# Six value tiles by chunk instead of four, with the prefix sums of squares between the last two tiles

### Which function is being tuned?

```python
h = rmsnorm(x, g_norm)              # x * rsqrt(mean(x*x) + eps) * g
z = jnp.einsum('btd,de->bte', h, w_in)
(cq, ckv_raw, kr, z_a, f_raw, qb_raw, i_raw, ...) = jnp.split(z, ...)
ckv = rmsnorm(ckv_raw, g_kv)        # latents
f = lb + (1 - lb) * sigmoid(f_raw)  # forget gates of the recurrence, 8 heads
# i_raw: the values of the recurrence, 512 wide
S = exp(last) * S + einsum('bshk,bshv->bhkv', kdec, vc)
...
y_prompt = rmsnorm(xp, g_final)
```

### Which lines change?

Six tiles instead of four are accumulated by chunk, each in its own PSUM bank; the nine tiles' banks are listed one by one, and the last three reuse banks 1, 2 and 6. The column sums go to bank 0, and of the row sums only the 136 own tokens' are made beside them. Tile seven follows with no wait. Tile eight waits for the first eviction, then the row sums of the 896 prefix tokens go to banks 3 to 5, after four evictions, and then the last tile. ScalarE takes the roots of the prefix sums ahead of the last eviction.

```diff
--- before.py
+++ after.py
@@ -235,11 +235,13 @@
             eng.wait_ge(s_ohi, k + 1)
             engine.tensor_tensor(ownLow[k % PARTS], ring[k % RING], ownHigh[k % PARTS].bitcast(F32), ALU.subtract)\
                 .then_inc(s_olp if by_pool(k) else s_olv, 1)
-        VALUE_BANK = (3, 4, 5, 6, 7)
-        BY_CHUNK = 4
-        FIRST_TOKENS = 128 * BY_CHUNK
+        BY_CHUNK = 6
+        VALUE_BANK = (2, 3, 4, 5, 6, 7, 1, 2, 6)
+        SUM_BANK = 3
+        FIRST_TILES = 4
+        FIRST_TOKENS = 128 * FIRST_TILES
         ADDED_BY_POOL = DC - 2
-        STAT_BANK = VALUE_BANK[BY_CHUNK]
+        STAT_BANK = 0
         B_LAT, B_KR, B_F = 4, 4 + KVC, 5 + KVC
 
         def wait_slot(eng, b):
@@ -352,17 +354,20 @@
                 weights(5)
                 act.wait_ge(s_stat, 1)
                 nc.scalar.activation(rstdN, bank(STAT_BANK, n=PT + 2), ACT.Sqrt, scale=1.0 / D, bias=epsilon).then_inc(s_root, 1)
-                act.wait_ge(s_stat, 2)
-                for dst, src in ((rstd[:, PRE:T], bank(2, at=PRE - 2 * SPAN, n=OWN)), (rstd[:, 0:SPAN], bank(0, n=SPAN)),
-                                 (rstd[:, SPAN:2 * SPAN], bank(1, n=SPAN)), (rstd[:, 2 * SPAN:PRE], bank(2, n=PRE - 2 * SPAN))):
-                    nc.scalar.activation(dst, src, ACT.Sqrt, scale=1.0 / D, bias=epsilon).then_inc(s_root, 1)
+                nc.scalar.activation(rstd[:, PRE:T], bank(STAT_BANK, at=16, n=OWN), ACT.Sqrt, scale=1.0 / D, bias=epsilon).then_inc(s_root, 1)
                 act.wait_ge(s_inv, 1)
                 act.wait_ge(s_hown, DC)
                 for i in range(PT + 2):
+                    if i == PT + 1:
+                        act.wait_ge(s_stat, 2)
+                        for x in range(3):
+                            n = min(SPAN, PRE - SPAN * x)
+                            nc.scalar.activation(rstd[:, SPAN * x:SPAN * x + n], bank(SUM_BANK + x, n=n), ACT.Sqrt, scale=1.0 / D,
+                                                 bias=epsilon).then_inc(s_root, 1)
                     act.wait_ge(s_vp, i + 1)
                     rows = 128 if i <= PT else NEW
                     dst = vP[:, i, :] if i <= PT else vS[0:NEW, :]
-                    nc.scalar.activation(dst, bank(VALUE_BANK[i % 5], rows), ACT.Copy, scale=rstdN[0:rows, i:i + 1])\
+                    nc.scalar.activation(dst, bank(VALUE_BANK[i], rows), ACT.Copy, scale=rstdN[0:rows, i:i + 1])\
                         .then_inc(s_ve, 1)
                 for b in range(SPLIT, B_LAT + SPLIT):
                     weights(b)
@@ -490,7 +495,7 @@
 
                 def value(i, c, x, w, start, stop):
                     t0 = (128 * i) if i < PT else (PRE + NEW if i == PT else PRE)
-                    return nc.tensor.matmul(bank(VALUE_BANK[i % 5]), x[c][:, t0:t0 + 128], flat(w[:, 4 * c:4 * c + 4, :]),
+                    return nc.tensor.matmul(bank(VALUE_BANK[i]), x[c][:, t0:t0 + 128], flat(w[:, 4 * c:4 * c + 4, :]),
                                             start=start, stop=stop)
                 for c in range(DC):
                     if c:
@@ -499,6 +504,8 @@
                     else:
                         pe.wait_ge(s_fh, 2)
                     for i in range(BY_CHUNK):
+                        if c == 0 and i == FIRST_TILES:
+                            pe.wait_ge(s_hh, 1)
                         value(i, c, hHigh, wHighAll, c == 0, False)
                     pe.wait_ge(s_hl, c + 1)
                     for i in range(BY_CHUNK):
@@ -515,20 +522,25 @@
                     t0 = (128 * i) if i < PT else (PRE + NEW if i == PT else PRE)
                     mm = nc.tensor.matmul(bank(STAT_BANK, at=i, n=1), squareSum[:, t0:t0 + 128], ones[:, 0:1], start=True,
                                           stop=True, skip_group_check=True)
-                mm.then_inc(s_stat, 1)
-                for s in range(3):
-                    mm = nc.tensor.matmul(bank(s, n=SPAN), ones, squareSum[:, SPAN * s:SPAN * s + SPAN], start=True, stop=True,
-                                          skip_group_check=True)
-                mm.then_inc(s_stat, 1)
-                for i in range(BY_CHUNK, PT + 2):
-                    if i == BY_CHUNK:
-                        pe.wait_ge(s_root, 1)
-                    else:
-                        pe.wait_ge(s_ve, i - 4)
+                nc.tensor.matmul(bank(STAT_BANK, at=16, n=OWN), ones, squareSum[:, PRE:T], start=True, stop=True, skip_group_check=True)\
+                    .then_inc(s_stat, 1)
+
+                def value_tile(i):
                     for part, (x, w) in enumerate(((hHigh, wHighAll), (hLow, wHighAll), (hHigh, wLowAll))):
                         for c in range(DC):
                             mm = value(i, c, x, w, part == 0 and c == 0, part == 2 and c == DC - 1)
                     mm.then_inc(s_vp, 1)
+                value_tile(BY_CHUNK)
+                pe.wait_ge(s_ve, 1)
+                value_tile(BY_CHUNK + 1)
+                pe.wait_ge(s_ve, 4)
+                for s in range(3):
+                    n = min(SPAN, PRE - SPAN * s)
+                    mm = nc.tensor.matmul(bank(SUM_BANK + s, n=n), ones, squareSum[:, SPAN * s:SPAN * s + n], start=True, stop=True,
+                                          skip_group_check=True)
+                mm.then_inc(s_stat, 1)
+                pe.wait_ge(s_ve, 5)
+                value_tile(BY_CHUNK + 2)
 
                 def project(b, first):
                     pe.wait_ge(s_bl, b - B_LAT + 1)
```

### What did one profiled run look like?

The page is one execution under the profiler, slowest core; times in us unless marked ns, Lnnn a source line. Parts: engine busy times, 40 slices in busy tenths (PEclk is TensorE's granted clock), DMA queues, the critical chain, the costliest instruction groups (busy, mean ns, idle before and its releaser), DMA issues. The chain is left out here.

```text
span 561.5 us, 8604 instructions; the slowest of 8 cores (544.6 to 561.5 us)
## 1 busy us (share of the span) xinstructions
PE 497.9 (89%) x3633; PEld 441.9 (79%) x3633; DVE 314.7 (56%) x401; ACT 209.5 (37%) x311; POOL 114.6 (20%) x79
## 2 busy tenths in 40 slices
PE   3869999999999998877978999998996399999965
PEld 2647899999999998767977998897973268658965
DVE  3895000445333335698999995598704275432733
ACT  5843030212111115475733445384434142321442
POOL 0660043322000002140044520001007300000830
PEclk9997999999999999997996999998999599999978
DMA  8840024102320000797464555385309800900601
GB/s 222 285 138 0 1 67 121 46 31 86 103 75 1 1 1 0 238 288 221 166 224 151 189 203 211 120 253 139 109 3 330 268 1 4 333 3 6 261 0 41
DMA packets 23768, 69.32 MB, mean 123 GB/s; under 512 B 3153, under 2 KB 5489, under 8 KB 23601
## 3 DMA queue, kind: packets, MB, share of 16 engines
q1 hardware_dynamic: 22034, 63.53, 35.6%
q0 software_dynamic: 1408, 4.72, 2.5%
q10 hardware_dynamic: 288, 0.52, 0.2%
HBM read 65.42 MB, written 2.29 MB: 121 GB/s over the span
## 5 line engine op out<-in xcount | busy, mean ns | idle before, releaser
L236 DVE TENSOR_TENSOR own_weights_low<-sb,own_weights_high 128x1024 bf16<-128x1024 f32 x56 | 71.3, 1311 | 9.5 <-PEq L288 5.3
L232 ACT CAST own_weights_high<-sb 128x1024 fp32r<-128x1024 f32 x56 | 57.4, 1045 | 46.2 <-PE ps L1057 34.4
L1050 PE MATMUL ps<-own_h_parts,own_weights_high 128*128 128x272 f32 x384 | 61.6, 304 | 4.7 <-DVE sb L918 2.2
L1050 PEld LDWEIGHTS ps<-own_h_parts,own_weights_high 128*128 128x128 f32 x384 | 52.1, 194 | 6.4 <-issue 3.5
L540 PE MATMUL ps<-h_high,weights_high 128*128 128x344 f32 x264 | 44.0, 322 | 0.6 <-DVE sb L457 0.6
L540 PE MATMUL ps<-h_low,weights_high 128*128 128x344 f32 x264 | 43.5, 320 | 0.0
L540 PEld LDWEIGHTS ps<-h_high,weights_high 128*128 128x128 f32 x264 | 41.7, 188 | 0.9 <-DVE sb L457 0.8
L540 PEld LDWEIGHTS ps<-h_low,weights_high 128*128 128x128 f32 x264 | 42.0, 188 | 0.0
L379 ACT ACTIVATE sb<-sb 128x1032 f32<-128x1032 f32 x8 | 8.5, 1066 | 88.4 <-DVE sb L457 88.4
L540 PE MATMUL ps<-h_high,weights_low 128*128 128x344 f32 x240 | 39.6, 320 | 0.0
L540 PEld LDWEIGHTS ps<-h_high,weights_low 128*128 128x128 f32 x240 | 38.2, 188 | 0.0
(11 more groups left out here) (316 smaller groups left out, 959.1 us busy)
## 6 DMA issues: line engine op xcount, KB each, us to landing
sb<-w_own SPq DMA_DIRECT2D x48, 512.0 KB, 4.5
raw_weights<-w_all SPq DMA_DIRECT2D x14, 512.0 KB, 4.0
sb<-w_branch SPq DMA_DIRECT2D x24, 256.0 KB, 6.1
sb<-w_mem SPq DMA_DIRECT2D x8, 512.0 KB, 8.5
sb<-w_out SPq DMA_DIRECT2D x8, 512.0 KB, 7.4
tokens<-x_t SPq DMA_DIRECT2D x7, 516.0 KB, 12.9
raw_weights<-w_own SPq DMA_DIRECT2D x3, 512.0 KB, 3.3
sb<-w_uq SPq DMA_DIRECT2D x3, 512.0 KB, 5.0
```

What stands on the lines that cost most here:

```text
L232: nc.scalar.copy(ownHigh[k % PARTS], ring[k % RING]).then_inc(s_ohi, 1)
L236: engine.tensor_tensor(ownLow[k % PARTS], ring[k % RING], ownHigh[k % PARTS].bitcast(F32), ALU.subtract)\
L1050: nc.tensor.matmul(out, ownHigh[k % PARTS][:, c, :], hParts[:, c, :], start=c == 0, stop=False, skip_group_check=True)
```

### How fast was the old version?

| | us |
|---|---|
| time, median of 3 runs | 567.01 |
| lowest, highest | 565.25, 604.90 |
| profiled execution, its own time | 563.38 |
| its span on the slowest core (core 1) | 561.5 |
| spans of the 8 cores | 544.6 to 561.5 |

### Did it help?

The kernel now needs 2.6% less time.

| | before | changed |
|---|---|---|
| time, us (median) | 567.33 | 552.64 |
| lowest, highest | 565.25, 604.90 | 551.42, 553.25 |
| ratio to before | | 0.9738, 95% interval 0.9709 to 0.9768 |
| profiled execution, its own time | 563.38 | 552.71 |
| its span on the slowest core | 561.5 (core 1) | 550.8 (core 1) |

The other three times of before (565.25, 567.01, 567.64) have the mean 566.6, so the change takes off 14.0 us. The forecast was 557.0 us, with 553.5 as the low end of its range: right in direction, and 4.4 us short of the gain. A gain of over 2% had been given a chance of 0.25; 2.6% were measured.

What follows compares the result with a forecast made beforehand. TensorE was taken as the engine everything waits for, itself waiting in the chunk stage. First projection 10.9 us earlier, less 1 us for the clock and 0.5 for later stages, given as 9.5 from about 566.5: 557.0 us, range 553.5 to 561.5.

Steps and rivals of the forecast that it cites:

- That 96 products stood in 30 us and had waits for 48 more: Chunk stage, 8.2 to 38.7 us: 96 value products need about 22.5 us, the waits take in 48 more (11.2 us).
- That the clock may still fall around the column sums, 1 us taken off: Column sums after the chunk stage: clock may fall to 0.50 as it did before; 1 us off the gain.
- That the column sums take 3 us "as before": Column sums behind the chunk stage: start 2.4 us later than before and take 3 us, unchanged.
- That the rest of the stage ends near 65.6 us, 10.9 us earlier: Column sums to first projection: projection starts near 65.6 us instead of 76.5, 10.9 us earlier.
- One core read for eight: First projection: its old start of 76.5 us and the 10.9 us shift were used for the whole kernel's gain.
- Half a microsecond taken off for later stages: Behind the first projection: gain arrives nearly whole, less half a microsecond for later stages on other cores.
- That the evictions, roots and the reciprocal would lie under other work: Before the projection: evictions done by about 54 us, ahead of need; roots and 5.7 us reciprocal under last tile and projection.
- The rival, clock at half for three tiles (573 us): Column sums through three remaining tiles: clock stays at half, 17 us more, about 573 us; no separate chance given.

### Why the direction was right and the size was short

The main cause of the gain is overlap at the start of the kernel. TensorE used to wait between chunks for VectorE's low halves, and then 2.64 us for the sum of the squares. Two more value tiles, 48 products of 0.234 us, now fill those waits. The first projection starts 12.4 us earlier (77.3 to 64.9 us, median of the cores), and the time fell by 14.0 us (566.6 to 552.6). With 53 idle products put in, so that the projection starts where it did, the kernel took 566.1 us beside 565.4 for the one before: within about 1 us, the gain is the earlier start.

Two causes make up the earlier start, and on core 1 they can be told apart. With 11 idle products in the last wait and nothing moved, the stretch from the column sums to the first projection took 31.9 us (on core 1 of the chip where that was run) and not 35.2: 3.3 us are the low clock that no longer comes. In the changed kernel that stretch takes 20.6 us, 11.3 us less again, as two tiles are gone from it. But the column sums start 2.95 us later there (44.30 for 41.35), so the filled waits are worth 8.3 us net. Together that is the 11.65 us of this core.

The two tiles earn their parts differently. With five tiles by chunk, on the cores that kept clear of the clock of 0.81, the projection came 6.1 us earlier: the fifth tile hides whole (5.6 us) and the low clock stays, on three of those four cores in full. The sixth brings 6.1 us more (64.9 for 71.0 us), of which the clock is more than half: it ends the chunk stage behind the squares instead of in front of them, so that by subtraction only some 2.7 us of it are hidden, but the wait is gone and the 3.4 us of low clock with it. The new order of the sums alone moved the projection by 0.3 us.

The forecast had these steps:

- **That 96 products stood in 30 us and had waits for 48 more**: right. The forecast had the chunk stage end at about 43.7 us with no wait; on core 1 the column sums began at 44.30 with none before them. The 0.6 us of difference come from the first chunk, which ended at 15.0 and not at 14.2 us: where they did not wait, its products stood 0.43 us apart until 13.4 us (in the kernel before until 11.9), and 0.23 from there on.
- **That the clock may still fall around the column sums, 1 us taken off**: wrong, and the step of the forecast that failed. The clock stayed at 1.00 on all eight cores from there to the projection and on to 226 us. The fall had followed the wait, not the short column sums: with only the last wait filled by 11 products in the kernel before, six of the eight cores had no stretch at 0.50 in this stage and the first projection came 3.4 us earlier; with the sums in the new order but the waits left in, it was at 0.50 again from 42 us on and the sums took 3.84 us. The Trainium skill, "TensorE: Matmul & The Clock Gate", Part 1, says that the throttled state is the default and that activity releases it; the traces agree, with 0.50 behind the wait and 1.00, on six of eight cores, where the wait was filled, and with the slower products at the very start of the kernel.
- **That the column sums take 3 us "as before"**: mis-sized, by the same step. That was their price in a stretch where the clock fell to 0.50 (2.85 us); at full clock they took 1.93 us. So the fall of the clock was counted twice, once in this term and once in the 1 us.
- **That the rest of the stage ends near 65.6 us, 10.9 us earlier**: right within 0.7 us for the core it was read from, which came to 64.88, 11.65 us earlier. The column sums gave 1.1 us, the longer first chunk took some 0.6 back. (The forecast's own terms add up to 65.4, and 10.9 less 1.5 is 9.4, where it has 9.5.)
- **One core read for eight**: the forecast took the 10.9 us from core 1, where the first projection started at 76.5 us; by the median of the cores it was 77.3, as the column sums started at 40.9 to 42.7 us (41.35 on core 1) and two cores had 10.2 us at half clock where core 1 had 6.8. Afterwards core 1 is the median, 64.9. So the shift is 12.4 us by the median and 11.65 by core 1.
- **Half a microsecond taken off for later stages**: no loss shows beyond the scatter. Kernels whose first projection came 3.4, 7.0 and 12.6 us earlier than before were 3.0, 7.2 and 13.6 us faster, and 3.0, 7.0 and 11.9 us by the median of the cores.
- **That the evictions, roots and the reciprocal would lie under other work**: right. No wait of TensorE shows between 12 and 65 us.
- **The rival, clock at half for three tiles (573 us)**: did not come.

Against 9.4 us that were counted on, 4.6 us came on top: 1.0 for the clock, 0.5 for later stages, 0.7 for the stage on core 1, 0.8 for the other cores, and 1.6 us that stay open. These 1.6 us lie between the 12.4 us of the first projection and the 14.0 us of the time, and without them the result would have been inside the range, whose end it missed by 0.9 us. Measured once more the same pair gave 12.6 us for the projection, 13.6 for the time and 11.9 by the median of the cores' spans; there the two slowest cores gained 13.4 and 13.5 us, the other six 9.0 to 12.9. In the first measurement's profiled executions core 1, the slowest in both, ended 10.7 us earlier with its projection 11.65 us earlier. So the surplus belongs to the slowest cores and isn't in every execution. Their wait in the standstill described at the end differs by 2 us and more from one execution to the next, which may be all of it; no run isolates it.

### What carries over to other kernels?

Look for an engine that waits while inputs trickle in and then does work that needs nothing more than those inputs: the waits can be filled with it, up to the point where its own work reaches the time of the last release, and here what the start gained came out at the end, within a microsecond or two. What goes beyond that point can still pay where it removes a wait that a low clock follows. When a row that a sum uses was timed at a low clock, ask what the engine did before the clock fell; if the change removes that wait, price the rows at full clock. Read the start of the critical stretch on every core, as the one in the page may be the one with the least to gain.

### What did the hardware show that was not expected?

**A granted clock of 0.81.** Four variants (11 idle products in the last wait; only the sums moved; five tiles by chunk; 53 idle products ahead of the last value tile) were profiled on one chip. There the cores of one die had a stretch of 15.1 to 15.3 us at 0.81 that began between 18.8 and 22.4 us (broken by 3.4 us at 0.50 on two cores of the kernel with only the sums moved), and others later; the other die had none before 235 us. In the changed kernel with the 53 idle products, core 5, windows (stretch, PE, PEld, DVE, ACT, POOL busy, clock, DMA share, GB/s) and then timeline of TensorE:

```profile
14.00:20.00 6.00, 6.00 (x26) 4.87 (x25) 5.02 (x3) 4.30 (x6) 2.52 (x2) 1.00 1.01 326
...
28.00:36.00 8.00, 8.00 (x32) 6.68 (x31) 8.00 (x4) 6.05 (x6) 5.81 (x3) 0.81 0.33 100
```

```profile
18.21 1.56 PE L498 MATMUL ps<-weights_low,h_high 128*128 128x512 f32 x6
19.60 1.56 PE L498 MATMUL ps<-weights_high,h_high 128*128 128x512 f32 x6
...
28.73 1.75 PE L498 MATMUL ps<-weights_high,h_high 128*128 128x512 f32 x6
30.31 1.75 PE L498 MATMUL ps<-weights_high,h_low 128*128 128x512 f32 x6
```

Six products start 1.39 us behind the six before at clock 1.00 (18.21 to 19.60) and 1.58 us at 0.81 (28.73 to 30.31). In this kernel, with its waits filled, the stretch costs time: the column sums start 2.5 us later on this die than on the other (46.3 for 43.8 us, medians), and this core's first projection 2.6 us later. With four tiles by chunk and the last wait filled it cost nothing up to there: the sums start at 41.0 to 42.1 us on the die at 0.81 and at 41.2 to 42.1 on the other, so the waits between chunks will have taken it up. In the profiled executions of the kernel before, of the changed one (twice) and of the changed one with 26 idle products, no core had any stretch at 0.81. The Trainium skill, "TensorE: Matmul & The Clock Gate", section "Seeing it yourself", has a peak-current limiter that takes a whole die to 13/16 of the clock once three of its cores run dense products, for as long as the load lasts. The level agrees (0.8125); the duration does not: the products of core 5 went on without a gap and the clock came back after 15.1 us, and in the first measurement of the changed kernel, where TensorE has no wait from 12 to 65 us on any core, it did not come at all.

**A standstill that picks the slowest core.** Around 416 to 434 us ScalarE and VectorE of some cores of one die stand still while 16 gathers run and ten blocks of branch weights are loaded. The changed kernel, core 1 and then core 5, the same window (stretch, PE, PEld, DVE, ACT, POOL busy, clock, DMA share, GB/s):

```profile
416.00:432.00 16.00, 3.19 (x18) 1.91 (x16) 1.72 (x3) 1.41 (x2) 10.09 (x11) 0.72 1.00 311
```

```profile
416.00:432.00 16.00, 15.45 (x105) 10.51 (x103) 12.20 (x22) 7.93 (x17) 10.16 (x10) 1.00 0.99 314
```

The instructions that ended it on core 1:

```profile
430.59 0.59 ACT L1484 COPY sb<-ps 128x512 f32<-128x512 f32 x1 [14.64 <-DMA raw_weights<-w_own]
...
433.57 0.42 DVE L1561 TENSOR_TENSOR sb<-ps,sb 128x256 f32<-128x256 f32 x1 [15.81 <-remote]
```

TensorE worked 3.2 us of 16 on core 1 and 15.5 on core 5, at the same 311 to 314 GB/s. Every profiled kernel of this case has it, on one die only, and the slowest core is on that die each time: here all four cores of the other die ended 16 to 19 us ahead of core 1. In the comparison it cancels only roughly. The longest wait of TensorE there was 13.3 us on core 1 before and 15.6 us in the changed kernel, 12.6 us when that was measured once more, and 13.4 us with 26 idle products; core 0 had no wait over 2 us before and 6.1 and 3.8 us in the changed kernel. A difference of 2 us in the time of the slowest core is within this. What holds the two engines was not tried.
